# Attention scores of 64-wide heads as three fp32r products in place of one fp32 product

### What is the reference?

```python
# branch b: 12 heads of 64, 512 tokens, causal with a forget bias
q = rms_norm_2(q, q_gain); k = rms_norm_2(k, k_gain)
sc = einsum('bqhd,bshd->bhqs', qb, k) * scale + cqb[..., None] - c[:, :, None, :]
p = softmax(where(key_pos <= qpos, sc, NEG));  out = einsum('bhqs,bshd->bqhd', p, v)
# branch a: 12 query heads of 64, each block of 128 queries sees its own and the preceding 128 keys
scores = einsum('bnqkgd,bnskd->bnkgqs', qb, kb) * (d ** -0.5)
# branch c: 4 heads of 128, 256 memory tokens; its scores stay one fp32 product
```

### What was edited?

For branches a and b each score block, one fp32 product of q and k, becomes three fp32r products that accumulate in one bank: high q by high k, high q by low k, low q by high k. The two heads of a pair alternate inside each part, and both banks are awaited ahead of the first product. A block of 128 key columns (the first block of each head) is computed 256 columns wide; only the columns that were read before are read. ScalarE copies the finished q or k tile to an fp32r tile, and VectorE subtracts it from the whole; the signal that q or k is ready moves from the normalised tile to this low part. Branch c keeps its single fp32 product. Some semaphores are merged without changing the order of the work.

```diff
         square_lo = sb("square_lo", [P, T], F32R, at_x2 + 50 * KB)
+        q_hi, q_lo = (sb(name, [P, T], F32R, at_x2 + at * KB) for name, at in (("q_hi", 54), ("q_lo", 56)))
+        k_hi, k_lo = (sb(name, [P, T], F32R, at_x2 + at * KB) for name, at in (("k_hi", 58), ("k_lo", 60)))
...
-            for k in (2 * p, 2 * p + 1):
-                slot, n = block_of(at.kind, k)
-                rows, width, k0 = rows_of(at.kind, slot), LEN[at.kind][n], KEY0[at.kind][n]
+            def bank_taken(k):
                 if p < 2:
                     pe.wait_ge(turned_copied, (at.base + (k - 3 + COPIES)).value())
                 else:
                     pe.wait_ge(score_read, (at.base + (k - 3 + READS)).value())
-                nc.tensor.matmul(attend_bank(k)[:, :width], q_t[rows, n * P:(n + 1) * P],
-                                 k_t[rows, k0:k0 + width], start=True, stop=True).then_inc(score_full, 1)
+            if at.kind == "c":
+                for k in (2 * p, 2 * p + 1):
+                    n = block_of(at.kind, k)[1]
+                    bank_taken(k)
+                    nc.tensor.matmul(attend_bank(k)[:, :MEM], q_t[:, n * P:(n + 1) * P], k_t[:, :MEM],
+                                     start=True, stop=True).then_inc(score_full, 1)
+                return
+
+            for k in (2 * p, 2 * p + 1):
+                bank_taken(k)
+            for part, (q_part, k_part) in enumerate(((q_hi, k_hi), (q_hi, k_lo), (q_lo, k_hi))):
+                for k in (2 * p, 2 * p + 1):
+                    slot, n = block_of(at.kind, k)
+                    rows, width, k0 = rows_of(at.kind, slot), max(LEN[at.kind][n], 2 * P), KEY0[at.kind][n]
+                    mm = nc.tensor.matmul(attend_bank(k)[:, :width], q_part[rows, n * P:(n + 1) * P],
+                                          k_part[rows, k0:k0 + width], start=part == 0, stop=part == 2)
+                    if part == 2:
+                        mm.then_inc(score_full, 1)
...
                 if s == 6 and w.first != "gate":
                     rstd_guess(act, T, w.rs_n)
+                if s == 7 and w.first not in ("gate", "qc"):
+                    high, whole = (k_hi, k_t) if w.first in ("kb", "ka") else (q_hi, q_t)
+                    act.wait_ge(head_made, (w.rs_n - 7).value())
+                    nc.scalar.activation(high[:, :], whole[:, :], ACT.Copy).then_inc(head_hi_ready, 1)
...
                     nc.vector.scalar_tensor_tensor(dst[:, :], plain[:, :], col(gain), rs[:, :],
-                                                   ALU.mult, ALU.mult).then_inc(ready, 1)
+                                                   ALU.mult, ALU.mult).then_inc(ready if w.first == "qc" else head_made, 1)
                 if s == 7 and w.prev == "z":
                     dve.drain()
                     nc.vector.tensor_tensor(z_t[:, :], z_t[:, :], z_exp[:, :], ALU.mult)
+                if s == 7 and w.first not in ("gate", "qc"):
+                    high, low = (k_hi, k_lo) if w.first in ("kb", "ka") else (q_hi, q_lo)
+                    dve.drain()
+                    dve.wait_ge(head_hi_ready, (w.rs_n - 7).value())
+                    nc.vector.tensor_tensor(low[:, :], dst[:, :], high[:, :].bitcast(F32), ALU.subtract).then_inc(ready, 1)
...
```

More of the change, by code:

```diff
@@ L354, in program @@
         sig_loaded = [sem(f"sigmoids{n}_loaded") for n in range(2)]
-        f_abs, f_ln, c_neg_ready, c_stored = sem("f_abs_ready"), sem("f_ln_ready"), sem("c_neg_ready"), sem("c_stored")
+        f_abs, f_from_act, c_neg_ready, c_stored = sem("f_abs_ready"), sem("f_raw_then_ln_ready"), sem("c_neg_ready"), sem("c_stored")
         neg_c_loaded = [sem(f"neg_c{n}_loaded") for n in range(2)]
@@ L359, in program @@
         plain_ready, square_hi_ready = sem("plain_ready"), sem("square_hi_ready")
-        sums_of_ones_ready = sem("blocks_and_ones_rounded")
+        head_made, head_hi_ready = sem("head_made"), sem("head_high_ready")
         z_made, z_exp_ready = sem("z_made"), sem("z_exp_ready")
-        f_raw_ready = sem("f_raw_ready")
         score_full, score_read = sem("score_full"), sem("score_read")
@@ L1175, in last_row_read @@
                 pe.wait_ge(row_read, 2 * PAIRS)
-                pe.wait_ge(sums_of_ones_ready, 1)
             windows(pe, pe_window, last_row_read)
@@ L1507, in _ @@
                     act.wait_ge(w_used, 4 * g + 4)
-                    nc.scalar.activation(f_c[:, :], acc[r % 2][:, :], ACT.Copy).then_inc(f_raw_ready, 1)
+                    nc.scalar.activation(f_c[:, :], acc[r % 2][:, :], ACT.Copy).then_inc(f_from_act, 1)
                     act.drain().then_inc(acc_free[r % 2], 1)
@@ L1517, in _ @@
                     act.drain()
-                    nc.scalar.activation(f_c[:, :], f_c[:, :], ACT.Ln, bias=1.0).then_inc(f_ln, 1)
+                    nc.scalar.activation(f_c[:, :], f_c[:, :], ACT.Ln, bias=1.0).then_inc(f_from_act, 1)
                 if s == 13:
@@ L1546, in last_sigmoid @@
                 nc.scalar.activation(blocks_r[:, :], blocks[:, :], ACT.Copy)
-                nc.scalar.activation(ones_r[:, :], ones[:, :], ACT.Copy).then_inc(sums_of_ones_ready, 1)
+                nc.scalar.activation(ones_r[:, :], ones[:, :], ACT.Copy)
+                act.drain()
             windows(act, act_window, last_sigmoid)
@@ L2071, in _ @@
                 if s == 5:
-                    dve.wait_ge(f_raw_ready, 1)
+                    dve.wait_ge(f_from_act, 1)
                     nc.vector.tensor_tensor(f_a[:, :], f_c[:, :], r_both[:, :], ALU.mult)
@@ L2078, in _ @@
                 if s == 8:
-                    dve.wait_ge(f_ln, 1)
+                    dve.wait_ge(f_from_act, 2)
                     nc.vector.tensor_scalar(f_a[:, :], f_a[:, :], 0.0, None, ALU.min)
```

### What did one profiled run look like?

One profiled execution on the slowest core, in us unless ns is written; L12 is line 12 of the kernel. 1 busy time (PEld: TensorE's weight loads), 2 busy tenths in 40 slices (PEclk: granted clock), 3 DMA queues, 4 the chain that ended last, 5 costly groups with the idle time before them and its releaser, 6 DMA issues.

```text
span 2146.3 us, 35680 instructions
## 1 busy us (share of the span) xinstructions
PE 2115.3 (99%) x12168; PEld 1835.3 (86%) x12168; DVE 1638.6 (76%) x2684; ACT 920.3 (43%) x1581; POOL 76.7 (4%) x145
## 2 busy tenths in 40 slices
PE   7999999999999999999999999999999999999999
PEld 6788888788887999999998888888787888888999
DVE  7887877775667888888886666666778776777987
ACT  6433454433335444444444444444545444223433
POOL 0000000000000000000000000000000000010000
PEclk9999999999999999999999999999999999999999
DMA  9766433565544343343333222222222223665543
GB/s 381 271 238 237 175 98 97 209 216 193 174 146 136 117 146 130 117 142 129 120 108 116 89 88 88 89 95 82 69 87 72 89 89 120 203 214 182 192 142 110
DMA packets 85935, 310.76 MB, mean 145 GB/s; under 512 B 9765, under 2 KB 12213, under 8 KB 77505
## 3 DMA queue, kind: packets, MB, share of 16 engines
q1 hardware_dynamic: 71568, 258.24, 35.8%
q0 software_dynamic: 11520, 46.68, 6.2%
q10 hardware_dynamic: 2738, 4.47, 0.5%
HBM read 284.41 MB, written 24.94 MB: 144 GB/s over the span
## 4 chain that ended last, share of the span: by engine, by line
PE 83%; DVE 6%; ACT 3%; DVEq 3%; DMA 2%; issue 2%; ACTq 1%; POOLq 0%
PE bank L425 18%; PE bank L427 17%; PE bank L426 17%; PE bank L1160 9%; PE bank L1162 9%; PE bank L1161 9%; DVE w_lo L419 2%; DMA w_raw<-stream 1%; ACT w_hi L409 1%; PE bank L551 1%; PE bank L582 1%; DVEq L414 1%; PE bank L564 1%; DVE wsum L1773 1%; ACT probs L634 1%
## 5 line engine op out<-in xcount | busy, mean ns | idle before, releaser
L425 PE MATMUL bank<-x_hi,w_hi 128*128 128x512 f32 x2000 | 789.8, 395 | 5.4 <-DVEq L681 1.9
L427 PE MATMUL bank<-x_hi,w_lo 128*128 128x512 f32 x2000 | 779.1, 390 | 0.0
L426 PE MATMUL bank<-x_lo,w_hi 128*128 128x512 f32 x2000 | 778.7, 389 | 0.0
L419 DVE TENSOR_TENSOR w_lo<-w_raw,w_hi 128x512 fp32r<-128x512 f32 x468 | 324.1, 693 | 316.3 <-ACT w_hi L409 288.5
L409 ACT ACTIVATE w_hi<-w_raw 128x512 fp32r<-128x512 f32 x468 | 295.9, 632 | 577.0 <-PE bank L427 476.5
L425 PEld LDWEIGHTS bank<-x_hi,w_hi 128*128 128x128 f32 x2000 | 375.5, 188 | 96.2 <-issue 8.9
L1160 PE MATMUL bank<-x_hi,pw_hi 128*128 128x256 f32 x1568 | 444.4, 283 | 0.7 <-issue 0.7
L1161 PE MATMUL bank<-x_lo,pw_hi 128*128 128x256 f32 x1568 | 443.9, 283 | 0.0
L1162 PE MATMUL bank<-x_hi,pw_lo 128*128 128x256 f32 x1568 | 443.9, 283 | 0.0
L427 PEld LDWEIGHTS bank<-x_hi,w_lo 128*128 128x128 f32 x2000 | 375.4, 188 | 79.6
L426 PEld LDWEIGHTS bank<-x_lo,w_hi 128*128 128x128 f32 x2000 | 375.8, 188 | 75.1 <-issue 0.2
(11 more groups left out here) (212 smaller groups left out, 1840.7 us busy)
## 6 DMA issues: line engine op xcount, KB each, us to landing
w_raw<-stream SPq DMA_DIRECT2D x234, 512.0 KB, 3.8
pw_raw<-stream SPq DMA_DIRECT2D x112, 512.0 KB, 4.7
wmod<-w_mod_rows SPq DMA_DIRECT2D x32, 1024.0 KB, 6.6
front_raw<-stream SPq DMA_DIRECT2D x16, 1024.0 KB, 9.8
wmod<-w_mod_rows POOLq DMA_DIRECT2D x16, 1024.0 KB, 5.3
sig_store<-logits POOLq DMA_DIRECT2D x45, 256.0 KB, 2.4
sig_back<-sig_store SPq DMA_DIRECT2D x8, 768.0 KB, 5.6
gate_sig<-sig_store SPq DMA_DIRECT2D x7, 768.0 KB, 5.5
```

Source lines behind the costliest of these rows:

```text
L419: nc.vector.tensor_tensor(w_lo[:, q, :], raw_quarter(s), w_hi[:, q, :].bitcast(F32), ALU.subtract).then_inc(lo_ready, 1)
L425: nc.tensor.matmul(bank_ap[:, :tokens], hi, x_hi[:, kx, :], start=start, stop=False)
L426: nc.tensor.matmul(bank_ap[:, :tokens], hi, x_lo[:, kx, :], start=False, stop=False)
L427: return nc.tensor.matmul(bank_ap[:, :tokens], lo, x_hi[:, kx, :], start=False, stop=stop)
```

### How fast was the old version?

| what | value |
|---|---|
| median of three runs | 2147.18 us (2146.41 to 2147.25) |
| the profiled execution, its own time | 2147.93 us |
| its span, first to last instruction | 2146.3 us |
| TensorE matmul busy | 2115.3 us, 99% of the span |
| VectorE busy | 1638.6 us, 76% |
| ScalarE busy | 920.3 us, 43% |
| granted TensorE clock | 1.000 (full speed, 2.4 GHz) |
| attention stage of b, 1173 to 1495 us: TensorE, VectorE, ScalarE busy | 322.00, 219.43, 141.59 us |
| attention stage of a, 1495 to 1683 us: TensorE, VectorE, ScalarE busy | 185.19, 144.75, 96.79 us |
| ScalarE copy of 128x512 to fp32r (line 409), mean | 632 ns |
| VectorE subtraction of 128x512 (line 419), mean | 693 ns |
| spacing of the fp32r products of 512 columns (lines 425 to 427) in the chain of waits | 0.23 us |

### What did the forecast say?

TensorE, busy nearly all the time, was taken to bound the attention stage: 8.5 us of waits for the low part (6.2 in b, 2.3 in a) less 3.8 us of saved passes gave +4.7 us, 2152 us, range 2147.5 to 2158.

### Did it help?

Run time went up by 0.59%.

The kernel after takes 2160.43 us (median of five runs, 2158.49 to 2161.59) against 2147.18 us (2146.41 to 2149.21): a ratio of 1.0059, with a 95% interval of 1.0048 to 1.0071. The profiled execution took 2161.59 us, with a span of 2160.0 us, 13.7 us over the span of before.

What follows compares the result with a forecast made beforehand.

Steps and rivals of the forecast that it cites:

- 8.5 us of waits: Scores of b and a: TensorE waits for the low part, 6.2 us over six b attentions and 2.3 us over a's.
- saved passes: TensorE's first score pairs: three passes instead of four save 0.4 us per b, 0.23 per a attention; second pairs nothing; 3.8 us.
- The direction: Whole kernel: net +4.7 us; slower by over 0.2% 0.60, within 0.2% 0.33, faster by over 0.2% 0.07.
- the wait in b: Between q and b's scores: copy, subtraction and hand-overs about 1.6 us against 0.59; about 1.0 us late, six times: 6.2 us.
- The two heads did run side by side: Score products: assumed to hold as fp32r too; otherwise some 12 us on top, about 2164 us, held for unlikely.
- VectorE's and ScalarE's extra work is otherwise hidden: Attention stage: beyond the waits for the low part, the added copy and subtraction cost no time.
- the bound of the stage: Attention stage: TensorE, busy nearly all the time at full clock, so what its stream loses or gains moves the end.
- a's loss: Waits in a: four attentions with 1.42 us of slack lose about 0.2 us each, two about 0.75: 2.3 us.

### Why was the prediction wrong?

The main cause of the measured +13 us is the split of q and k into high and low parts, not the products: with the split made and the scores left as the old fp32 product the kernel took 2162.34 us (ratio 1.0066), with the three products alone and no split 2146.45 us (ratio 0.9997). About half of it came in b (5.47 us), where TensorE waits for the low part, and half in a (6.90 us), where the copy and the subtraction lengthen the row of VectorE's and ScalarE's work that bounds that stage. The b stage runs here from the finishing of b's first q to that of a's first q, the a stage from there to the finishing of c's first q. The prediction forecast slower, 2152 us in a range of 2147.5 to 2158, as 8.5 us of waits less 3.8 us of saved passes (it counted one run of a score block's columns through TensorE as a pass, four before and three after); the kernel took 2160.43 us.

**The direction and the wait in b: right, the size a little short.** The prediction said that the low part comes 1.0 us after TensorE would start the scores, in six b attentions. The first score of b followed the end of q by 1.78 us instead of 0.59, so 1.19 us late: copy, subtraction and hand-overs took 1.78 us where the prediction had put 1.6. With the split made and awaited, and the old fp32 product, the b stage was 324.03 us; with the same split made but not awaited it was 317.36 us, against 317.07 before. So to within 0.3 us the wait is all that the split costs in b.

**The saved passes: mis-sized.** The prediction took 0.4 us for each b attention, 0.23 us for each a attention and nothing for the second score blocks of an attention (256 columns, and 128 widened to 256), 3.8 us in all. With the products alone, measured from the last product of the weights ahead of the scores to the first one behind them, the first score blocks of b (512 and 384 columns) saved 0.27 us (1.75 for 2.02), those of a (256 columns) 0.16 us (1.22 for 1.38), and the second blocks, where the widening eats the saved pass, lost 0.05 us each: 6 x (0.27 + 0.16 - 0.10) = 2.0 us. The two heads did run side by side: by an estimate from the spacing of 0.23 us for 512 columns, six products of 512 columns and six of 384 would take 2.4 us one after the other, and the chain of waits gave them 1.43 us. On this the Trainium skill, "TensorEngine Tiling (Array Packing)", section "Theoretical Speedup", gives up to 2x where a dimension is at most 64, as the contraction is here; 2.4 over 1.43 is 1.7, which agrees with its bound.

**"VectorE's and ScalarE's extra work is otherwise hidden": this step failed, in a.** The prediction took TensorE as the bound of the stage from its being busy nearly all the time, and put a's loss at 2.3 us of waits for the low part less 1.4 us of passes, 0.9 us. The a stage lost 6.90 us, of which the waits for the low part that the profile lists make 1.3 us, in two attentions (in one of the other four the first score came 0.19 us later behind q, where 0.2 was forecast). In its windows the chain from one q to the next ran over VectorE and ScalarE already before the change, through the new q, the product of z with its sigmoid, the low part of the weights and the softmax of the attention, and TensorE met it at the product of the probabilities with the values (the values product), where it waited 1.1 us at the longest. TensorE's high busy share hid this, since its own stream was nearly as long: behind that wait the chain stayed with TensorE for a window. Of the three windows with an a attention that follow each other, the first has no z product between q and the low part under which ScalarE's copy could hide, and VectorE waits 0.70 us for it: the interval from its q to the next grew by 1.39 us (27.73 to 29.12, about the copy's 0.63 and the subtraction's 0.69). The next two grew by 1.10 (29.46 to 30.56) and 0.78 us (28.57 to 29.35), where about 0.78 us is the subtraction with its drain; the other 0.3 us of the second no run takes apart.

Two runs show it. With the split made and no one waiting for the low part, the a stage still took 202.03 us against 194.89, and the values product waited 9.2 us instead of 2.8. With half of a reciprocal (1.75 us on VectorE) left out of each of the six windows that hold an a attention, the rest as in the change, the a stage fell to 192.39 us and the values product's wait to 0.3 us, though the wait for the low part was the same 1.3 us: of the 10.5 us taken from VectorE's queue the stage gave back 9.4. That also tells why the saved passes gave nothing in a: with the products alone the a stage was 194.80 us against 194.89.

The subtraction of 0.69 us, put behind q and z in VectorE's queue, moved the weights' low part and the product of the attention's output with z, both behind it in the queue, by 0.79 us against the z product ahead of it (from 0.76 and 1.55 us to 1.55 and 2.34 us behind its start), though neither needs it. On this the Trainium skill, "TensorE: Matmul & The Clock Gate", section "Architectural detail: the array is 16× 32×32, not 1× 128×128", says that ScalarE and VectorE work through their queues in strict order; the trace agrees.

**What the sum missed, by stages.** Before to after: b +5.47 us (forecast 6.2 - 2.4 = 3.8), a +6.90 us (forecast 2.3 - 1.4 = 0.9), the rest +1.70 - 0.37 us (forecast none). The 1.70 us behind a holds about ten microseconds at a mean granted clock of 0.83 (1820 to 1830 us), which the profiles of before and of the split made but not awaited do not have there. The kernel with the products alone has such a stretch too (0.83 over 1800 to 1810 us), so it needs neither the split nor its wait; whether the change brings it is left open. In the a stage the granted clock fell too, for about 3 us each behind two of the waits of 2.0 and 2.1 us, but that did not set its length: the kernel with the split made but not awaited held full clock through a and took as long there (202.03 us against 201.79).

### What carries over to other kernels?

Where TensorE is busy for 98% or 99% of a stage, as it was in a before the change, another engine can still set its pace: follow the chain of waits from one piece of the loop to the same piece of the next, and if it runs over VectorE and ScalarE, count the instructions that a change puts on their queues at their full length (here 9.4 of 10.5 us came back when VectorE's work was cut). A split into high and low parts is paid behind the operand it splits; if that operand is awaited within a microsecond, as q was here in b (0.59 us of slack against 1.78 us of copy, subtraction and hand-overs), the difference is paid as a wait of TensorE, and only a saving of passes larger than that is worth it. Before pricing saved passes, price the stage's real bound: passes saved on an engine that waits at the end of the loop gave nothing here (the a stage took 194.80 us with the products alone, 194.89 us before).

### What was not expected of the hardware?

In the kernel after, behind two of TensorE's waits ahead of the product with the values, the granted clock dropped to its lower level (1.2 GHz): the mean over 1540 to 1560 us was 0.91, and the timeline shows products of 512 columns 0.43 us apart instead of 0.23, after TensorE had stood idle for 2.12 us and then worked for under 2 us.

```profile
1553.03 0.88 PE L597 MATMUL bank<-probs_t,v_n 128*64 128x128 f32 x12 [2.12 <-ACT probs_t L662]
...
1555.13 0.63 PE L427 MATMUL bank<-x_lo,w_hi 128*128 128x512 f32 x1
1555.56 0.63 PE L428 MATMUL bank<-x_hi,w_lo 128*128 128x512 f32 x1
```

Waits of the same length in the kernel with the split made but not awaited, 2.08 and 2.04 us, left the clock at 1.00 through the whole a stage, so such a wait does not bring the drop every time (timeline of that kernel):

```profile
1547.14 0.88 PE L593 MATMUL bank<-probs_t,v_n 128*64 128x128 f32 x12 [2.08 <-ACT probs_t L658]
...
1548.29 0.40 PE L427 MATMUL bank<-x_lo,w_hi 128*128 128x512 f32 x1
1548.52 0.39 PE L428 MATMUL bank<-x_hi,w_lo 128*128 128x512 f32 x1
```

Further on the same shows: the kernel before had been idle for 1.88 us at 1807.43 us and kept full clock, the kernel with the products alone had been idle for 1.87 us at 1805.41 us and ran at a mean of 0.83 over 1800 to 1810 us. What decides between the two is left open.
